# Odd mixer of a diffusion backbone step: another order of its input chunks, scan tasks at equal distances, and reciprocals cut into three pieces

## The chip, the cores and the metric

The kernel runs on one core of a Trainium2 chip. Its time is the device time of one execution in microseconds (us). A run is timed several times, and the median counts; one more execution is recorded by the profiler. TensorE multiplies matrices, VectorE and ScalarE work element by element, GpSimd does some products of blocks, and SyncE queues the loads.

## The reference

A step of a model with two layers on 384 tokens (128 context and 256 latent ones) of width 1024. Each layer is a half SwiGLU, a mixer and a half SwiGLU. The change is in the mixer of the odd layer, a gated linear recurrence in both directions with 8 heads of 128x128 state:

```python
def hgrn2_bidir(u, lb_l, s0, norm_g):
    q, zf, zb, v, g = jnp.split(u, [HG_KW, 2 * HG_KW, 3 * HG_KW, 3 * HG_KW + HG_VW], axis=-1)
    ...
    kf, gf = hgrn2_gates(heads_k(zf), ...)   # decays and keys, forward
    kb, gb = hgrn2_gates(heads_k(zb), ...)   # and backward
    o_f, s_f = gla_chunk_scan(q, kf, v, gf, s0[:, 0])
    o_b, s_b = gla_chunk_scan(rev(q), rev(kb), rev(v), rev(gb), s0[:, 1])
    o = o_f + rev(o_b)
    o = rms_norm(o, norm_g) * jax.nn.silu(g)
    return o.reshape(B, T, HG_VW), jnp.stack([s_f, s_b], axis=1)
# around it: u = modulated_norm(x) @ mix1_w_in, and x = x + gate * (result @ mix1_w_out)
```

## The kernel before

Weights come in **chunks** of 1024x256 (two DMAs each, two slots). ScalarE rounds a chunk into a high part (`split_hi`, L579), VectorE subtracts it from the raw weights to get the low part (`split_lo`, L852), and TensorE does three products for each product (`mm3`, L1285 to L1287). The odd mixer has 20 input chunks and 4 output chunks. An input chunk belongs to a **pair** of heads and is one of five parts: q, zf, zb, v, g. `HG_ORDER` says in which order they come. A chunk has eight **k steps** (k = 0 to 7) of six TensorE instructions.

The scan of a pair is ten **tasks**, which TensorE runs between k steps, at the places that a table gives (`HG_SLOTS`: chunk, then k, then pair and task):

- levels 0 to 6: TensorE does one group of products (L1625; ahead of level 0 the diagonal, L1618). ScalarE has to put the keys of the level together first (`join_keys`, L767). VectorE grows keys (L1173) and queries (L1181) and keeps the level's products (L1197). The next level on TensorE waits for the grown queries, for the joined keys, and for its bank, which VectorE's keeping frees.
- task 7 turns keys (L1633), and ScalarE copies them (L777).
- task 8 makes states (L1642), which ScalarE copies (L785) and VectorE passes on (L1208); meanwhile TensorE makes values (L1652, L1657), and then the carried part (L1665), which waits for VectorE.
- task 9 is the mean of squares (L1672); ScalarE takes the root (L801) and VectorE the reciprocal (L1222).

Then the result is multiplied by norm weight and gate, and split into high and low for the output product (ScalarE `y_hi` L809, VectorE `y_lo` L1228). TensorE begins the output product of the first six heads (L1285 with `yh`, in the chunks 20 and 21), and the last two heads follow.

All engines run their instructions in the order written. At the end of a chunk ScalarE copies the projection out of the banks (`copy_chunk`: q L731, z parts L735 and L736, v L725 and L726, g L733) and at once splits the chunk after the next (L579). Behind a z part come four more instructions that make decays (L750, L751). Only then does it come to the joins of tasks that stand in the next chunk. VectorE likewise begins each chunk with a `split_lo`. The line that makes this order on ScalarE is in `mix1`:

```python
for k, (pair, task) in slots.items():
    if task < LEVELS: join_keys(pair, task)
    elif k != 7 and task in after: after[task](pair)
if i < 20: copy_chunk(i)
for k, (pair, task) in slots.items():
    if task in after and k == 7: after[task](pair)
```

GpSimd multiplies the decays into block products (L561) and adds the keys (L564), which the diagonal needs.

Of the kernel before, what the change touches and what calls it, by code (L numbers as in the profile page):

```python
# [71 lines left out]
def shape_constants():  # L72
# [18 lines left out]
    for tt in range(2):  # L91
# [10 lines left out]
HG_ORDER = [(0, 0), (0, 1), (0, 2), (0, 3), (1, 0), (1, 1), (1, 2), (0, 4), (1, 3), (2, 0), (2, 1), (2, 2),  # L102
            (1, 4), (2, 3), (3, 0), (3, 1), (3, 2), (2, 4), (3, 3), (3, 4)]
HG_AT = {chunk: i for i, chunk in enumerate(HG_ORDER)}
HG_TASKS = [f"level{lv}" for lv in range(LEVELS)] + ["turn", "values", "mean"]
HG_SLOTS = {
# [6 lines left out]
}  # L113
MEAN_AT = {pair: i for i, slots in HG_SLOTS.items() for pair, task in slots.values() if task == 9}
# [11 lines left out]
def build(nc, x_prompt, x_sample, cache_k, cache_v, state_hgrn, c, c_ctx, ada_w, ada_b, norm_g,  # L126
# [5 lines left out]
    with ExitStack() as ctx:  # L132
# [85 lines left out]
        yh = at("yh", [P, HG_HEADS, T], F32R)  # L218
        yl = at("yl", [P, HG_HEADS, T], F32R)
# [6 lines left out]
        yt = [at("yt", [P, T]), rr]  # L226
# [68 lines left out]
        s_ga = sem("bank_read_by_scalar")  # L295
        s_ud = sem("o_summed")
# [6 lines left out]
        s_pl = sem("pool_step")  # L303
# [61 lines left out]

        def y_of(head):
            return yt[head % 2][:, :]
# [130 lines left out]
        def _(pool):  # L498
# [48 lines left out]
            steps = [0]  # L547

            def link(ins):

                steps[0] += 1
                ins.then_inc(s_pl, 1)
                pool.wait_ge(s_pl, steps[0])

            def block_products(pair):
                b = pair % 2
                for d in range(2):
                    pool.wait_ge(s_dec, 2 * pair + d + 1)
                    for lv in range(LEVELS):
                        t = block_total(pair, d, lv).rearrange("p (n two) -> p n two", two=2)  # L560
                        link(nc.gpsimd.tensor_tensor(block_total(pair, d, lv + 1), t[:, :, 0], t[:, :, 1], ALU.mult))  # L561
                if pair:
                    pool.wait_ge(s_gb, fill_no[pair - 1, "level5", 1] + 1)
                nc.gpsimd.tensor_tensor(ksum[:, :, :], hk[b][:, 0, :, :], hk[b][:, 1, :, :], ALU.add).then_inc(s_tot, 1)  # L564
# [9 lines left out]
        def _(act):  # L574
# [137 lines left out]
            def mix1(s):  # L712
                n0 = BASE[s]

                def copy_chunk(i):
# [6 lines left out]
                    if part == 4 and pair:  # L722
                        act.wait_ge(s_yo, 2 * pair)
# [80 lines left out]
                def y_hi(pair):  # L804

                    for h in range(2):
                        head = 2 * pair + h
                        act.wait_ge(s_oy, head + 1)
                        nc.scalar.activation(yh[:, head, :], y_of(2 * pair + h), ACT.Copy).then_inc(s_oh, 1)  # L809

                after = {7: turned, 8: summed, 9: rooted}
                for i in range(22):
                    slots = HG_SLOTS[i] if i in HG_SLOTS else {}
                    for k, (pair, task) in slots.items():
                        if task < LEVELS:
                            join_keys(pair, task)
                        elif k != 7 and task in after:
                            after[task](pair)
                    if i < 20:
# [4 lines left out]
                    for k, (pair, task) in slots.items():  # L824
                        if task == 9:
                            y_hi(pair)
# [14 lines left out]
        def _(dve):  # L841
# [305 lines left out]
            def mix1(s):  # L1147
# [18 lines left out]
                def grow_keys(pair, lv):  # L1166

                    dve.wait_ge(s_jk, 7 * pair + lv + 1)
                    if lv == 0:
                        dve.wait_ge(s_tot, pair + 1)  # L1170
# [30 lines left out]
                def pass_state(pair, h):  # L1201
# [3 lines left out]
                    dve.wait_ge(s_st0[b], 32 * (pair // 2 + 1))  # L1205
                    for d in range(2):
# [6 lines left out]
                def gate_o(pair, h):  # L1213
                    dve.wait_ge(s_osq, 2 * pair + h + 1)
# [551 lines left out]
```

## Time and profile before

| what | value |
|---|---|
| median of 3 runs | 1894.24 us |
| the three runs | 1889.66, 1894.24, 1894.31 us |
| the profiled execution: time, span of the core | 1890.31 us, 1888.6 us |
| TensorE busy over the span | 1765.3 us (93%) |
| VectorE, ScalarE, GpSimd busy | 1162.5, 664.9, 135.8 us |
| mean granted clock of TensorE | 0.952 of full speed |
| the odd mixer's stretch, 1240 to 1585 us: TensorE, VectorE, ScalarE busy | 302.85, 202.06, 148.21 us |

### The profile page before, as it was taken

The page shows a single profiled execution, that of the slowest core. Times are in us where ns is not written, and L with a number is a line of the kernel's source. Part 1 is how long each engine was busy: PE and PEld are TensorE (multiplying, and loading weights), DVE is VectorE, ACT ScalarE, POOL GpSimd, SP SyncE. Part 2 cuts the span into 40 slices and gives each one's busy share as a digit, 9 for nine tenths or more (in the row PEclk, how much of TensorE's full clock was granted, in tenths as well). Part 3 has the DMA queues.
Part 4 walks back from the last instruction along what each step waited for, and adds up shares of the span by engine and source line. Part 5 has one row for each costly group of instructions (what it writes and reads, how often), then busy time and mean ns, then how long its engine had stood idle before and what let it go on. Part 6 is the DMA issues. An engine that isn't in the chain of part 4 may idle for free.

```text
span 1888.6 us, 26791 instructions
## 1 busy us (share of the span) xinstructions
PE 1765.3 (93%) x9814; PEld 1634.4 (87%) x9814; DVE 1162.5 (62%) x2002; ACT 664.9 (35%) x872; POOL 135.8 (7%) x196
## 2 busy tenths in 40 slices
PE   6799999899999899999799999899898877999997
PEld 2799999677657899999799999868898877999996
DVE  2687876722322778876878886646657557853334
ACT  2334322412221543422443432243453434434322
POOL 0000000022000000000000000012110100000000
PEclk9899999999658999999899999999999988999999
DMA  9266655475102366655466655643222203644341
GB/s 323 83 181 184 184 162 166 142 232 164 39 1 68 107 184 187 186 160 166 122 184 188 184 161 167 183 140 103 81 86 75 93 28 90 189 124 132 109 127 64
DMA packets 349009, 262.05 MB, mean 139 GB/s; under 512 B 15257, under 2 KB 326802, under 8 KB 348946
## 3 DMA queue, kind: packets, MB, share of 16 engines
q1 hardware_dynamic: 325746, 191.45, 34.8%
q0 software_dynamic: 18432, 67.12, 11.2%
q10 hardware_dynamic: 4768, 2.62, 0.5%
q8 instruction: 42, 0.69, 0.2%
q14 instruction: 21, 0.17, 0.0%
HBM read 258.01 MB, written 3.15 MB: 138 GB/s over the span
## 4 chain that ended last, share of the span: by engine, by line
PE 86%; DVE 7%; issue 2%; SPq 2%; DMA 2%; ACT 1%; POOL 0%; ACTq 0%; DVEq 0%
PE bank L1285 24%; PE bank L1287 23%; PE bank L1286 23%; PE bank L1625 3%; PE bank L1314 2%; DVE xf L973 2%; PE bank L1583 1%; DMA ada<-in_ada_w 1%; PE bank L1303 1%; PE bank L1366 1%; DVE xl L981 1%; DVE rr L964 1%; PE bank L1561 1%; PE bank L1558 1%; PE bank L1384 1%
## 5 line engine op out<-in xcount | busy, mean ns | idle before, releaser
L852 DVE TENSOR_TENSOR w_lo<-w_raw,w_hi 128x2048 fp32r<-128x2048 f32 (+1 forms) x188 | 389.1, 2070 | 453.9 <-ACT w_hi L579 452.4
L1285 PE MATMUL bank<-xh,w_hi 128*128 128x384 f32 x1664 | 563.9, 339 | 0.3 <-issue 0.3
L1286 PE MATMUL bank<-xl,w_hi 128*128 128x384 f32 x1664 | 557.4, 335 | 0.0
L1287 PE MATMUL bank<-xh,w_lo 128*128 128x384 f32 x1664 | 557.4, 335 | 0.0
L579 ACT ACTIVATE w_hi<-w_raw 128x2048 fp32r<-128x2048 f32 (+1 forms) x188 | 325.6, 1732 | 335.7 <-PE bank L1287 301.5
L1285 PEld LDWEIGHTS bank<-xh,w_hi 128*128 128x128 f32 x1664 | 313.7, 189 | 3.4 <-issue 3.4
L1286 PEld LDWEIGHTS bank<-xl,w_hi 128*128 128x128 f32 x1664 | 313.8, 189 | 0.0
L1287 PEld LDWEIGHTS bank<-xh,w_lo 128*128 128x128 f32 x1664 | 313.3, 188 | 0.0
L875 DVE SCALAR_TENSOR_TENSOR acc<-ada,cond,acc 128x256 f32<-128x256 f32 x686 | 301.9, 482 | 10.5
L1285 PE MATMUL bank<-gg,w_hi 128*128 128x384 f32 x768 | 260.8, 340 | 1.2 <-DVE gg L1129 1.2
L1287 PE MATMUL bank<-gg,w_lo 128*128 128x384 f32 x768 | 259.6, 338 | 0.0
L1286 PE MATMUL bank<-gg,w_hi 128*128 128x384 f32 x768 | 259.3, 338 | 0.0
L513 POOL DMA_DIRECT2D ada<-in_ada_w x128 | 96.0, 751 | 1346.2 <-DVE acc L875 1035.6
L1285 PEld LDWEIGHTS bank<-gg,w_hi 128*128 128x128 f32 x768 | 144.2, 188 | 2.3 <-DVE gg L1129 1.4
L1286 PEld LDWEIGHTS bank<-gg,w_hi 128*128 128x128 f32 x768 | 144.3, 188 | 0.0
L1287 PEld LDWEIGHTS bank<-gg,w_lo 128*128 128x128 f32 x768 | 144.2, 188 | 0.0
L624 ACT ACTIVATE gg<-g_raw 128x384 f32 (+1 forms) x88 | 46.2, 526 | 251.9 <-DVE g_raw L1022 251.9
L621 ACT ACTIVATE silu_a<-bank 128x384 f32<-128x384 f32 x88 | 43.2, 491 | 200.1 <-PE bank L1287 189.9
L1380 PE MATMUL bank<-xh,w_hi 128*128 128x384 f32 x96 | 40.0, 417 | 26.6 <-ACT xh L610 26.6
L1314 PE MATMUL bank<-ada,cond 128*2 128x256 f32 x240 | 54.5, 379 | 4.9 <-DMA ada<-in_ada_w 2.9
L1033 DVE TENSOR_TENSOR gg<-g_raw,gg 128x384 f32 (+1 forms) x88 | 48.8, 554 | 15.2 <-ACT gg L624 15.2
L1625 PE MATMUL bank<-xf 128*128 128x128 f32 x192 | 31.3, 322 | 24.4 <-issue 21.1
(183 smaller groups left out, 1723.7 us busy)
## 6 DMA issues: line engine op xcount, KB each, us to landing
w_raw<-in_ffn_w SPq DMA_DIRECT2D x176, 512.0 KB, 5.0
ada<-in_ada_w POOLq DMA_DIRECT2D x128, 512.0 KB, 4.0
w_raw<-in_mix_w_in SPq DMA_DIRECT2D x56, 512.0 KB, 4.6
w_raw<-in_ffn_w SPq DMA_DIRECT2D x64, 384.0 KB, 3.5
w_raw<-in_ffn_w SPq DMA_DIRECT2D x64, 320.0 KB, 3.9
first_ada<-in_ada_w SPq DMA_DIRECT2D x8, 1024.0 KB, 13.3
w_raw<-in_mix_w_out SPq DMA_DIRECT2D x16, 512.0 KB, 5.6
bias<-in_na_rpb SPq DMA_DIRECT2D x16, 96.0 KB, 6.6
```

The lines of the kernel that those rows point to most:

```text
L513: pool.dma_start(ada[half][:, :, :], src[:, half * 4:half * 4 + 4, bass.ds(col, 256)]).then_inc(s_adaw[half], 16)
L579: nc.scalar.activation(w_hi[slot][:, 0:size], w_raw[slot][:, 0:size], ACT.Copy).then_inc(s_hi, 1)
L621: nc.scalar.activation(silu_a[slot][:, :], ps[2 * slot][:, 0:T], ACT.Silu).then_inc(s_sa, 1)
L624: nc.scalar.activation(gg[:, bass.ds(cc, 1), 0, :].rearrange("p a t -> p (a t)"), g_raw[slot][:, :], ACT.Copy).then_inc(s_gh, 1)
L852: nc.vector.tensor_tensor(w_lo[slot][:, 0:size], w_raw[slot][:, 0:size], w_hi[slot][:, 0:size].bitcast(F32), ALU.subtract).then_inc(s_lo, 1)
L875: ins = nc.vector.scalar_tensor_tensor(acc[:, cnd, :], ada[half][:, k, :], scalar, acc[:, cnd, :], ALU.mult, ALU.add)
L1033: nc.vector.tensor_tensor(gg[:, bass.ds(cc, 1), 1, :].rearrange("p a t -> p (a t)"), g_raw[slot][:, :], gg[:, bass.ds(cc, 1), 0, :].rearra ...
L1285: nc.tensor.matmul(out, ah, bh, start=first, stop=False)
L1286: nc.tensor.matmul(out, ah, bl, start=False, stop=False)
L1287: return nc.tensor.matmul(out, al, bh, start=False, stop=last)
L1314: last = nc.tensor.matmul(ps[7][0:2, 0:256], cond[:, k, :], ada[k // 4][:, k % 4, :], start=(k == 0), stop=(k == KT - 1))
L1625: last = nc.tensor.matmul(bank[:, cc * P:(cc + 1) * P], joint[lv % 2][:, h, cc * P:(cc + 1) * P], both_ways(qq, h, cc, lv), start=True, st ...
```

## The change

The chunks of the four gates (part 4) move to the end of the input chunks. The table of tasks is made by a formula: the 40 tasks stand 10/3 k steps apart, from chunk 3, k = 5, to chunk 19, k = 7. The reciprocal of a head is cut into three of 128 columns; each piece also multiplies the head's sum by norm weight and reciprocal, and the six pieces of a pair follow the levels 0 to 5 of the next pair (for the last pair all six follow its task 9). The gate is multiplied later, once its chunk is there (`gate_y`). The result has a tensor of its own for each head (`yn`). GpSimd adds the keys first, and multiplies block products level by level. The output chunks 20 and 21 take four heads first, then wait for two more.

```diff
+HG_ORDER = [(0, 0), (0, 1), (0, 2), (0, 3), (1, 0), (1, 1), (1, 2), (1, 3), (2, 0), (2, 1), (2, 2), (2, 3),
+            (3, 0), (3, 1), (3, 2), (0, 4), (3, 3), (1, 4), (2, 4), (3, 4)]
...
-    8: {2: (0, 9), 5: (1, 0), 7: (1, 1)}, 9: {3: (1, 2), 7: (1, 3)}, 10: {3: (1, 4), 7: (1, 5)},
...
+    for t in range(4 * len(HG_TASKS)):
+        eighth = 8 * 3 + 5 + 10 * t // 3
+        slots.setdefault(eighth // 8, {})[eighth % 8] = (t // len(HG_TASKS), t % len(HG_TASKS))
...
             def block_products(pair):
+                pool.wait_ge(s_dec, 2 * pair + 2)
                 if pair:
                     pool.wait_ge(s_gb, fill_no[pair - 1, "level5", 1] + 1)
+                nc.gpsimd.tensor_tensor(ksum[:, :, :], hk[b][:, 0, :, :], hk[b][:, 1, :, :], ALU.add).then_inc(s_ks, 1)
+                for lv in range(LEVELS):
+                    for d in range(2):
...
                     if part == 4 and pair:
-                        act.wait_ge(s_yo, 2 * pair)
+                        act.wait_ge(s_yg, 2 * pair)
...
+                    for pair in range(4):
+                        if i == HG_AT[pair, 4] + 1:
+                            y_hi(pair)
                     if i < 20:
                         copy_chunk(i)
...
-                def scale_y(pair, h):
-                    dve.wait_ge(s_ga, scalar_reads[fill_no[pair, "mean", h]])
-                    dve.wait_ge(s_yo, 2 * pair + h + 1)
-                    link(nc.vector.reciprocal(orr[h][:, :], orr[h][:, :]))
-                    nc.vector.tensor_tensor(y_of(2 * pair + h), y_of(2 * pair + h), orr[h][:, :], ALU.mult).then_inc(s_oy, 1)
...
+                def root_of(pair, h, c):
+                    rows = slice(c * P, (c + 1) * P)
+                    if c == 0:
+                        dve.wait_ge(s_ga, scalar_reads[fill_no[pair, "mean", h]])
+                    link(nc.vector.reciprocal(orr[h][:, rows], orr[h][:, rows]))
+                    ins = nc.vector.scalar_tensor_tensor(yn[:, 2 * pair + h, rows], ps[6 + h][:, rows], vt[:, V_HG:V_HG + 1],
+                                                         orr[h][:, rows], ALU.mult, ALU.mult)
...
+                def gate_y(pair):
                     dve.wait_ge(s_pj, pj0[s] + HG_AT[pair, 4] + 1)
+                    dve.wait_ge(s_yo, 2 * pair + 2)
+                    for h in range(2):
+                        y = yn[:, 2 * pair + h, :]
+                        nc.vector.tensor_tensor(y, y, sg[:, h, :], ALU.mult).then_inc(s_yg, 1)
...
+                        if pair and task < 2 * TB:
+                            root_of(pair - 1, task // TB, task % TB)
...
+                    elif task == 9 and pair == 3:
+                        for h in range(2):
+                            for c in range(TB):
+                                root_of(pair, h, c)
...
+                    for pair in range(3):
+                        if i == HG_AT[pair, 4] + 1:
+                            gate_y(pair)
                     if i in HG_SLOTS:
                         for pair, task in HG_SLOTS[i].values():
                             after_task(pair, task)
...
                     for pair in range(4):
...
+                        if i == HG_AT[pair, 4] + 1:
+                            y_lo(pair)
...
-                            pe.wait_ge(s_ol, 6)
+                            pe.wait_ge(s_ol, 4)
                         pe.wait_ge(s_lo, n0 + i + 1)
-                        out_products(i, heads, 0, 6, between)
+                        out_products(i, heads, 0, 4, between)
+                        pe.wait_ge(s_ol, 6)
+                        out_products(i, heads, 4, 6, between)
```

The new table places the tasks as follows (chunk and its part: k of each task, L0 to L6 the levels, T turn, S states and values, M mean):

| chunk | part | tasks | chunk | part | tasks |
|---|---|---|---|---|---|
| 3 | v, pair 0 | 5: L0 | 12 | q, pair 3 | 3: L1, 6: L2 |
| 4 | q, pair 1 | 0: L1, 3: L2, 7: L3 | 13 | zf, pair 3 | 1: L3, 5: L4 |
| 5 | zf, pair 1 | 2: L4, 5: L5 | 14 | zb, pair 3 | 0: L5, 3: L6, 7: T |
| 6 | zb, pair 1 | 1: L6, 4: T, 7: S | 15 | g, pair 0 | 2: S, 5: M |
| 7 | v, pair 1 | 3: M, 6: L0 of pair 1 | 16 | v, pair 3 | 1: L0 of pair 3, 4: L1, 7: L2 |
| 8 | q, pair 2 | 1: L1, 5: L2 | 17 | g, pair 1 | 3: L3, 6: L4 |
| 9 | zf, pair 2 | 0: L3, 3: L4, 7: L5 | 18 | g, pair 2 | 1: L5, 5: L6 |
| 10 | zb, pair 2 | 2: L6, 5: T | 19 | g, pair 3 | 0: T, 3: S, 7: M |
| 11 | v, pair 2 | 1: S, 4: M, 7: L0 of pair 2 | | | |

Three places show what moves. The first is ScalarE at level 5 of pair 2, whose join writes `ksum` from `hk_77`. Before, it stands behind the copies and the split (`w_hi`) at the end of a q chunk:

```order
L731 ACTIVATE hq_74<-bank 128x384 x2
L740 DMA st_91<-in_state_hgrn 128x2x128 x2
L579 ACTIVATE w_hi<-w_raw 128x2048
L767 ACTIVATE ksum<-hk_77 128x12x32 x2
L767 ACTIVATE xf<-hk_77 128x6x64 x2
```

With the change the same join stands behind the end of a zf chunk:

```order
L730 ACTIVATE hp_76<-bank 128x384
L731 ACTIVATE hk_78<-bank 128x384
...
L574 ACTIVATE w_hi<-w_raw 128x2048
L745 ACTIVATE hp_76<-hp_76,lb 128x384
L746 ACTIVATE hk_78<-hk_78,lb 128x384
L745 ACTIVATE hp_76<-hp_76,lb 128x384
L746 ACTIVATE hk_78<-hk_78,lb 128x384
L762 ACTIVATE ksum<-hk_77 128x12x32 x2
```

So the four decay instructions of pair 3 now stand ahead of this join as well.

The second place is VectorE behind level 1 of pair 1. Before, both whole reciprocals (`osq`) stand there, then a split, and then the next level:

```order
L1197 COPY_PREDICATED amat_87<-same,bank 128x384
L1222 RECIPROCAL osq_94<-osq_94 128x384
L1223 TENSOR_TENSOR yt<-yt,osq_94 128x384
L1222 RECIPROCAL osq_95<-osq_95 128x384
L1223 TENSOR_TENSOR rr<-rr,osq_95 128x384
L852 TENSOR_TENSOR w_lo<-w_raw,w_hi 128x2048
L1173 TENSOR_TENSOR hk_78<-hk_78,tots_84 128x96x4
```

With the change one piece follows the level:

```order
L1194 COPY_PREDICATED amat_87<-same,bank 128x384
L1215 RECIPROCAL osq_94<-osq_94 128x128
L1216 SCALAR_TENSOR_TENSOR yn<-bank,vt,osq_94 128x128
L1170 TENSOR_TENSOR hk_78<-hk_78,tots_84 128x96x4
```

The third place is VectorE at the end of the mixer, from the state pass of pair 3 (`st_93`). Before:

```order
L1208 SCALAR_TENSOR_TENSOR st_93<-st_91,tots_85,bank 128x128
L1216 SCALAR_TENSOR_TENSOR yt<-bank,vt,xf 128x384
L1216 SCALAR_TENSOR_TENSOR rr<-bank,vt,xf 128x384
L1222 RECIPROCAL osq_94<-osq_94 128x384
...
L1228 TENSOR_TENSOR yl<-yt,yh 128x384
L1228 TENSOR_TENSOR yl<-rr,yh 128x384
L1000 TENSOR_SCALAR hgate<-prm 128x16
```

With the change (`yl` at first is that of pair 2, then that of pair 3):

```order
L1206 SCALAR_TENSOR_TENSOR st_93<-st_91,tots_85,bank 128x128
L1215 RECIPROCAL osq_94<-osq_94 128x128
L1216 SCALAR_TENSOR_TENSOR yn<-bank,vt,osq_94 128x128
...
L1215 RECIPROCAL osq_95<-osq_95 128x128
L1216 SCALAR_TENSOR_TENSOR yn<-bank,vt,osq_95 128x128
L1232 TENSOR_TENSOR yl<-yn,yh 128x384 x2
L847 TENSOR_TENSOR w_lo<-w_raw,w_hi 128x2048
L1226 TENSOR_TENSOR yn<-yn,xf 128x384 x2
L1232 TENSOR_TENSOR yl<-yn,yh 128x384 x2
```

The low part of pair 2 now stands behind all six pieces of pair 3.

## Rows read from the trace of the kernel before

**Rows 1.** TensorE's waits, 1240 to 1585 us: us in total, times, longest

```profile
PE bank L1625 <- issue: 21.1, 5, 6.7
PE bank L1285 <- DVE yl L1228: 7.4, 1, 7.4
PE bank L1285 <- issue: 3.6, 2, 3.3
```

**Rows 2.** Timeline of TensorE: start, us, instruction, idle before it

```profile
1364.99 2.90 PE L1625 MATMUL bank<-xf 128*128 128x128 f32 x12 [5.64 <-issue]
```

**Rows 3.** Chain that ended last, pairs 0 and 1: start, us, what

```profile
1335.27 1.78 PE bank L1642 x16
...
1339.29 0.89 PE bank L1665 x8
...
1372.10 1.34 PE bank L1625 x12
...
1377.61 1.34 PE bank L1625 x12
```

**Rows 4.** Timelines of ScalarE and TensorE behind a v, a q and a zf chunk

```profile
1282.68 0.60 ACT L725 ACTIVATE hv<-bank 128x512 f32<-128x512 f32 x1 [6.96 <-PE bank L1287]
1285.24 0.99 ACT L767 ACTIVATE xf<-hk 128x384 f32<-128x384 f32 x2
1301.38 0.49 ACT L731 ACTIVATE hq<-bank 128x384 f32<-128x384 f32 x1 [3.96 <-PE bank L1287]
1304.16 0.93 ACT L767 ACTIVATE ksum<-hk 128x384 f32<-128x384 f32 x2
1313.73 0.49 ACT L735 ACTIVATE hp<-bank 128x384 f32<-128x384 f32 x1 [1.66 <-PE bank L1287]
1319.24 0.94 ACT L767 ACTIVATE xf<-hk 128x384 f32<-128x384 f32 x2
1320.28 1.58 PE L1625 MATMUL bank<-xf 128*128 128x128 f32 x12 [1.08 <-issue]
```

**Rows 5.** Groups of VectorE and ScalarE: busy us, mean ns, idle before

```profile
L1197 DVE COPY_PREDICATED amat<-same,bank 128x384 f32<-128x384 uint8 x56 | 33.1, 591 | 2.9
L1173 DVE TENSOR_TENSOR hk<-hk,tots 128x384 f32<-128x384 f32 x48 | 25.0, 561 | 1.4 <-ACT xf L767 1.4
L1222 DVE RECIPROCAL osq<-osq 128x384 f32<-128x384 f32 x8 | 20.3, 2544 | 3.2 <-ACT osq L801 3.2
L1208 DVE SCALAR_TENSOR_TENSOR st<-st,tots,bank 128x128 f32<-128x128 f32 x16 | 4.6, 344 | 24.8 <-ACT ktok L785 24.8
L1137 DVE RECIPROCAL srec<-ssum 128x1 f32<-128x1 f32 x24 | 3.7, 154 | 1.5 <-ACT prob L686 1.5
L785 ACT ACTIVATE ktok<-bank 128x256 f32<-128x256 f32 x8 | 2.7, 389 | 3.9 <-PE bank L1642 3.9
```

**Rows 6.** Timeline of TensorE at the first level, then the chain behind it

```profile
1290.97 2.31 PE L1625 MATMUL bank<-xf 128*128 128x128 f32 x12 [3.09 <-DVE amat L1189]
1297.79 1.45 PE bank L1625 x12
```

**Rows 7.** Chain that ended last, end of the mixer

```profile
1543.62 0.59 ACT osq L801
1544.23 2.56 DVE osq L1222
...
1551.64 0.69 PE bank L1285
...
1555.96 1.93 ACT w_hi L579
1557.98 2.29 DVE w_lo L852
```

**Rows 8.** Timeline of ScalarE: a table load and the roots behind it

```profile
1482.62 1.28 ACT L801 ACT_TABLE_LOAD   x1 [2.38 <-issue]
1483.92 1.05 ACT L801 ACTIVATE osq<-bank,lb 128x384 f32<-128x384 f32 x2
```

More of the change, by code:

```diff
@@ L295, in build @@
         s_ga = sem("bank_read_by_scalar")
+        s_ks = sem("keys_summed")
+        s_yg = sem("o_gated")
         s_ud = sem("o_summed")
@@ L546, in _ @@
                     window(i - 3)
[L547 to L553, printed above, removed]
             def block_products(pair):
                 b = pair % 2
[L557 to L561, printed above, removed]
+                pool.wait_ge(s_dec, 2 * pair + 2)
                 if pair:
                     pool.wait_ge(s_gb, fill_no[pair - 1, "level5", 1] + 1)
-                nc.gpsimd.tensor_tensor(ksum[:, :, :], hk[b][:, 0, :, :], hk[b][:, 1, :, :], ALU.add).then_inc(s_tot, 1)
+                nc.gpsimd.tensor_tensor(ksum[:, :, :], hk[b][:, 0, :, :], hk[b][:, 1, :, :], ALU.add).then_inc(s_ks, 1)
+                for lv in range(LEVELS):
+                    for d in range(2):
+                        t = block_total(pair, d, lv).rearrange("p (n two) -> p n two", two=2)
+                        ins = nc.gpsimd.tensor_tensor(block_total(pair, d, lv + 1), t[:, :, 0], t[:, :, 1], ALU.mult)
+                    ins.then_inc(s_tot, 1)
+                    pool.wait_ge(s_tot, LEVELS * pair + lv + 1)
             for s in range(2, n_stages):
@@ L1168, in grow_keys @@
                     dve.wait_ge(s_jk, 7 * pair + lv + 1)
-                    if lv == 0:
-                        dve.wait_ge(s_tot, pair + 1)
+                    if lv:
+                        dve.wait_ge(s_tot, LEVELS * pair + lv)
+                    else:
+                        dve.wait_ge(s_ks, pair + 1)
                     for d in range(2):
@@ L1243, in after_task @@
                             pass_state(pair, h)
-                        for h in range(2):
-                            gate_o(pair, h)
                         if pair < 3:
                             start_pair(pair + 1)
+                    elif task == 9 and pair == 3:
+                        for h in range(2):
+                            for c in range(TB):
+                                root_of(pair, h, c)
                 copy_rows(s, 0)
@@ L1259, in mix1 @@
                             after_task(pair, task)
+                    if i == 3:
+                        ada_step(s, i)
+                    if i == 20:
+                        gate_y(3)
                     for pair in range(4):
-                        if i == MEAN_AT[pair]:
-                            for h in range(2):
-                                scale_y(pair, h)
-                        if i == min(MEAN_AT[pair] + 1, 21):
-                            for h in range(2):
-                                y_lo(pair, h)
+                        if i == HG_AT[pair, 4] + 1:
+                            y_lo(pair)
                 out_projection(s, n0 + 20, n_pairs[s])
```

44 lines of the change are left out of this document (18 added, 26 removed), and 6 rows, old and new, of the table HG_SLOTS.

## The prediction

> **What bounds the kernel now.** I began with the busy shares and the chain that ended last: TensorE is the bound almost everywhere, so the change is worth what TensorE's idle time and its clock in the odd mixer are worth. Hence the waits of TensorE in 1240 to 1585 us came next [rows 1]. The reader is to see 21.1 us in front of levels, five waits, in front of which the profile names nobody; 7.4 us for the last low part; 3.3 us (the longest of 3.6) in the output product; and one more of 3.09 at the first level [rows 6]. Together 34.9 us.
>
> Then I asked what ends them. Three of the five level waits (5.64 is one [rows 2], three make 19.0) stand where VectorE does two whole reciprocals of 2.54 us [rows 5]; until their results are there, ScalarE in turn waits with the next join behind it. The other two are 1.08 us each, and the timeline shows whose they are [rows 4]: ScalarE starts copying a zf chunk at 1313.73, and its next join starts at 1319.24, 5.51 later, because the split and four decay instructions stand between; the level starts at 1320.28, 1.04 behind the join's start. Behind a q chunk the same distance is 1304.16 - 1301.38 = 2.78, behind a v chunk 1285.24 - 1282.68 = 2.56. So a level can't start earlier than about 6.6 us after the end of a z chunk, 3.85 after a q chunk, 3.6 after a v chunk (distance + 1.04, and 0.04 from the chunk's end to the copy). A g chunk is copied in one part too; I take it like v.
>
> TensorE's own pace: level to level with four k steps between takes 1377.61 - 1372.10 = 5.51, of which the level is 1.34 [rows 3]; a k step is thus 1.04 us.
>
> Last, the clock. Behind a long wait the matmuls are slower: the level at 1290.97 took 2.31 instead of 1.34, and level and three k steps took 1297.79 - 1290.97 = 6.82 instead of 4.46, that is 2.36 more [rows 6]. At the end, two k steps took 1555.96 - 1551.64 = 4.32 instead of 2.08, 2.2 more [rows 7]. The six waits over 3 us cost 13.6 us together in this way (these two are the first and the last; 2.27 each); the two of 1.08 cost 0.27 each. Sum 14.1.
>
> **The change, part by part.**
>
> *What goes.* All these waits: the reciprocals leave the place behind level 1, the first level no longer meets VectorE busy, the two zf waits move, and the end moves. 34.9 + 14.1 = **49.0 us**, if nothing takes their place.
>
> *New waits for joins.* The old table has levels at k = 2 or later, or k = 7; the new one puts eight where ScalarE is still behind the previous chunk. The wait is the distance above less the k steps done, 1.04 x (k + 1), and less a level of 1.34 that stands at k = 7 of the chunk before:
> chunk 4, k 0, after v: 3.6 - 1.0 = 2.6;
> chunk 6, k 1, after zf: 6.6 - 2.1 = 4.5;
> chunk 8, k 1, after v: 1.5;
> chunk 9, k 0, after q: 2.8;
> chunk 10, k 2, after zf, a level before it: 6.6 - 3.1 - 1.3 = 2.1;
> chunk 13, k 1, after q: 1.8;
> chunk 14, k 0, after zf: 5.5;
> chunk 18, k 1, after g: 1.5.
> Sum **22.3 us**. The other levels come late enough (chunk 5, k 2: 3.85 - 3.1 - 1.3 is below nothing).
>
> *New waits around the states.* Task 8 of pair 0 stands at k = 7 of a zb chunk, so ScalarE copies the states only behind splits and decays, 5.55 after the chunk's end, then 0.39 for a copy and 2 x 0.34 for VectorE's pass [rows 5]: 6.6. TensorE reaches the carried part after 1339.29 - 1335.27 = 4.02 [rows 3]: wait 2.6. In chunk 11 (k 1) it has two k steps more: 0.5. In chunk 15 the copy of the turned keys waits in the same way behind chunk 14's decays: 2.0. Sum **5.1 us**.
>
> *VectorE.* A level costs it 4 x 0.56 + 2 x 0.59 = 3.4 [rows 5]. A piece: a reciprocal of one column takes 0.154, of 384 columns 2.54, so 128 lie between a third, 0.85, and a third and a whole fixed part, 1.0; I take 0.95, the straight line. With the product over 128 columns (0.34, the nearest row) a piece is 1.3. Level and piece make 4.7, plus a share of 0.9 of the 2.29 us split [rows 7], against 4.8 that TensorE takes from task to task (10/3 k steps and a level). Eighteen levels carry a piece. VectorE falls 0.8 behind per level and has about 2.5 of room (a level needs only the queries and the first keep of the one before), and each of TensorE's waits above lets it catch up; so only pair 3, whose levels sit behind g chunks, waits: 1.2 us (bounds 0 and 3). In chunk 16, split, `gate_y`, keys and diagonal stand in line before level 0: ScalarE's split starts 0.7 behind the chunk (2.6 less the 1.9 of the split), VectorE's 2.0 after that [rows 7], then 2.29 + 2 x 0.56 + 2 x 0.56 + 0.56, less overlaps: 7.5 after the chunk, where TensorE arrives after 2.1 + 1.34. Of that 4.0, 0.9 are paid today as well at each level 0: 3.1 more. Sum **4.3 us**.
>
> *The end.* The last pair has no next levels. Its roots stand at k = 7 of chunk 19, so ScalarE does them behind the copy of the last gate and a split (2.6 together, as behind a v chunk) and a table load. The row shows 1.28 for the load, and the root starts 0.02 behind it [rows 8]. The Trainium skill's page "ScalarE: Activation LUTs", section "What ACT_TABLE_LOAD costs", counts 2.66 us for a switch, with a drain of 1.38; here no drain shows, so the measurement decides, and by the page the wait below would be 1.4 longer. VectorE begins 0.61 after the root's start [rows 7]: 4.5 after the chunk. Six pieces are 7.7, and the low part of pair 2, which chunk 20 needs for its heads 4 and 5, stands behind them, 1.0 more: 13.2. TensorE has the mean (1.3) and four k steps (4.2) in front: wait **7.8 us**, in the place of 7.4. I name it the largest of the new waits.
>
> *Hidden.* GpSimd's new order: the sum of keys comes earlier, the products are needed later than today; were that cover gone, a level would wait about 3 us once per pair. `gate_y` is 1.1 per pair on VectorE, in the lines above for pair 0, in the slack for others. Four table loads of 1.28 us fewer on ScalarE: they stand before a wait for TensorE, so nothing is gained.
>
> *The clock again.* Four new waits are over 3 us in one piece (4.5, 5.5, 4.0, 7.8): 4 x 2.27 = **9.1 us**. Five are between 2 and 2.8. The rows on both sides are 1.08 us, which cost 0.27, and 3.09, which cost 2.36: between 1.4 and 11.4 for the five. I take 0.9 each, **4.5 us**, as they lie nearer to the upper one but a shorter gap leaves more work around it.
>
> Sum: 22.3 + 5.1 + 4.3 + 7.8 + 9.1 + 4.5 = 53.1 new, 49.0 old: +4.1. From the profiled execution's own 1890.31 (span 1888.6 and 1.7 around it) that is 1894.4. That execution lies with the lowest of the three runs, 3.9 below their median; runs of the change will scatter alike, so I say **1895 us**: no change that can be told. A measurement of this kernel tells 0.3%, 5.7 us, from no change.
>
> **The rivals.**
> *Faster, the clock holds.* If the clock falls only behind waits as long as the three reciprocal ones (over 5 us), two of the new waits cost 4.5 and nothing else is lost: +4.1 - 4.6 - 4.5 = -5.0, and with VectorE's 4.3 also hidden -9: 1884. Against it: 3.09 and the 3.3 were enough before. 0.13.
> *Faster, the end is cheaper.* If the root and the pieces of pair 3 overlap with the output product so far that the 7.8 and their clock go, 10 less: 1884. Against it: the order of VectorE's instructions. 0.07.
> *Slower, VectorE becomes the bound.* If a piece costs 1.7 instead of 1.3 (it reads a bank of TensorE's and waits for its own reciprocal), each of eighteen levels loses 0.4, 7 in all, and the end 2.4: 1903. It decides from 1.5 us per piece on. For it: VectorE has no room in these levels; against it: the measured widths. 0.16.
> *Slower, the clock falls at every wait over 1.5 us.* Eight waits at 2.27 instead of 4.5 in all: +13 above the forecast at most, 1901 as a middle. For it: the level behind 3.09 us was as slow as that behind 6.7. 0.16.
>
> **How the numbers follow.** Forecast 0.48. Faster by over 0.3%: 0.13 + 0.07 = 0.20; slower: 0.32; same: 0.48. The range goes from 1885 to 1904: the lower end is the clock that holds, the upper VectorE's bound; the forecast's own range is 1889 to 1899.
>
> **What would show it.** Right: no wait behind level 1; waits of TensorE in front of levels of about 4.5 (chunk 6) and 5.5 us (chunk 14), each ended by a ScalarE join that follows decays; 7 to 8 us in the output product ended by the low part; sum of waits in the mixer 37 to 42 against 34.9. Pieces of 0.95 us. Wrong: a sum below 30; joins that end before TensorE arrives; a granted clock near full speed throughout the mixer; waits ended by VectorE's keeps in pairs 1 and 2.

## The result and the profile after

The changed kernel takes 1903.0 us (median of 5, 1901.1 to 1904.8); the kernel before 1894.3 in the same comparison (1889.7 to 1896.1). The ratio is 1.0050, 95% interval 1.0034 to 1.0065: slower by half a per cent, some 8.7 us. The forecast was 1895 and no change that can be told; the time lies in the stated range (1885 to 1904), 8 us above the forecast and outside the forecast's own range of 1889 to 1899. The execution profiled took 1901.07 us (span 1899.3).

TensorE's waits, 1240 to 1590 us of the changed kernel, which answer to [rows 1]: us in total, times, longest.

```profile
PE bank L1636 <- issue: 21.7, 8, 5.5
PE bank L1296 <- DVE yl L1232: 7.7, 1, 7.7
PE bank L1636 <- DVE amat L1186: 5.1, 2, 4.0
...
PE bank L1676 <- DVE st L1206: 3.1, 2, 2.6
PE bank L1653 <- ACT ktok L772: 2.3, 1, 2.3
...
PE bank L1636 <- DVE amat L1194: 0.5, 1, 0.5
```

Where the old kernel had five waits in front of levels, three of them 5.6 to 6.7 us long (L1625 there, L1636 here), the new one has eight of 1.5 to 5.5 us that sum to nearly the same; the wait at the end stays as long. The waits for the states and the turned keys are new, and so is one of 4.0 us at pair 3's first level; the one at pair 0's first level went from 3.09 to 1.02. These rows sum to 40.3 us (40.29 from the single waits), against 34.9 before [rows 1, 6].

What stands ahead of such a level is read from ScalarE, here around the end of chunk 13, a zf chunk (it answers to [rows 4]). Columns as there.

```profile
1443.39 0.51 ACT L731 ACTIVATE hk<-bank 128x384 f32<-128x384 f32 x1
1443.76 1.93 ACT L574 ACTIVATE w_hi<-w_raw 128x2048 fp32r<-128x2048 f32 x1
1445.56 0.73 ACT L745 ACTIVATE hp<-hp,lb 128x384 f32<-128x384 f32 x1
...
1447.77 0.94 ACT L762 ACTIVATE ksum<-hk 128x384 f32<-128x384 f32 x2
```

The copy of the bank, the split (L574), the decays, and only then the join (L762) for a level that TensorE wanted at the first k step of chunk 14. It got it after 5.53 us of idling:

```profile
1448.81 2.90 PE L1636 MATMUL bank<-xf,ksum 128*128 128x128 f32 x12 [5.53 <-issue]
```

The end answers to [rows 7]. VectorE's timeline:

```profile
1544.34 0.95 DVE L1215 RECIPROCAL osq<-osq 128x128 f32<-128x128 f32 x1 [10.87 <-ACT osq L796]
1545.33 0.35 DVE L1216 SCALAR_TENSOR_TENSOR yn<-bank,vt,osq 128x128 f32<-128x128 f32 x1
...
1551.83 1.02 DVE L1232 TENSOR_TENSOR yl<-yn,yh 128x384 fp32r<-128x384 f32 x2
1552.76 2.28 DVE L847 TENSOR_TENSOR w_lo<-w_raw,w_hi 128x2048 fp32r<-128x2048 f32 x1
```

Six pieces of 1.25 us from start to start, then the low part of pair 2 (L1232), on which TensorE waits 7.68 us, then the split of the weights.

The clock, in stretches of 8 us behind the eight waits of 2 us and more (4.50, 2.60, 2.80, 2.11, 5.53, 2.27, 4.04, 7.68). Columns: the stretch, its length, TensorE busy (instructions), granted clock, DMA share, GB/s.

```profile
1321.20:1329.20 8.00, 8.00 (x44) 0.79 0.42 133
1338.20:1346.20 8.00, 8.00 (x49) 0.79 0.12 35
1371.20:1379.20 8.00, 7.98 (x45) 0.79 0.41 132
1389.60:1397.60 8.00, 8.00 (x44) 0.80 0.41 133
1448.80:1456.80 8.00, 7.99 (x38) 0.66 0.42 135
1467.90:1475.90 8.00, 8.00 (x52) 0.79 0.42 139
1488.70:1496.70 8.00, 8.00 (x55) 0.81 0.25 85
1552.90:1560.90 8.00, 8.00 (x36) 0.76 0.39 131
```

A mean below 1.00 says that TensorE was at the lower of its two clock levels for a part of the 8 us; a mean of 0.79 is a loss of 8 x 0.21 = 1.7 us of work. The eight lose 14.5 us. Behind the waits of 1.54 to 1.88 us the clock stayed at 1.00.

Where the time went: call the stretch from the first product of chunk 3 to the first of chunk 22 the mixer. It took 1561.72 - 1273.74 = 288.0 us before and 1571.32 - 1274.78 = 296.5 after, 8.6 more; waits are 5.4 of it.

### The profile page after: what moved, and what is told of

Its sections match the earlier page's. It is cut to its first block, busy times and chain, and to the rows that moved or that the text cites. A ratio compares the mean times of both kernels' runs of the same rounds, so it can differ in the third digit from the quotient of the medians.

```text
span 1899.3 us, 26828 instructions
## 1 busy us (share of the span) xinstructions
PE 1770.2 (93%) x9814; PEld 1637.8 (86%) x9814; DVE 1169.2 (62%) x2034; ACT 660.7 (35%) x869; POOL 139.8 (7%) x196
## 4 chain that ended last, share of the span: by engine, by line
PE 85%; DVE 7%; issue 3%; ACT 2%; SPq 2%; DMA 1%; POOL 0%; DVEq 0%; POOLq 0%; ACTq 0%
PE bank L1296 23%; PE bank L1298 23%; PE bank L1297 23%; PE bank L1636 2%; PE bank L1325 2%; DVE xf L968 1%; PE bank L1594 1%; PE bank L1314 1%; DMA ada<-in_ada_w 1%; PE bank L1377 1%; ACT w_hi L574 1%; DVE rr L959 1%; PE bank L1572 1%; PE bank L1569 1%; SPq L410 1%
## 5 line engine op out<-in xcount | busy, mean ns | idle before, releaser
L574 ACT ACTIVATE w_hi<-w_raw 128x2048 fp32r<-128x2048 f32 (+1 forms) x188 | 325.6, 1732 | 341.1 <-PE bank L1298 306.6
L1296 PEld LDWEIGHTS bank<-xh,w_hi 128*128 128x128 f32 x1664 | 314.0, 189 | 3.5 <-issue 3.4
L1298 PE MATMUL bank<-gg,w_lo 128*128 128x384 f32 x768 | 259.6, 338 | 0.0
L1391 PE MATMUL bank<-xh,w_hi 128*128 128x384 f32 x96 | 40.3, 420 | 26.2 <-ACT xh L605 26.2
L1391 PEld LDWEIGHTS bank<-xh,w_hi 128*128 128x128 f32 x96 | 22.5, 234 | 35.4 <-issue 25.6
```

The source lines that it names most:

```text
L574: nc.scalar.activation(w_hi[slot][:, 0:size], w_raw[slot][:, 0:size], ACT.Copy).then_inc(s_hi, 1)
L1296: nc.tensor.matmul(out, ah, bh, start=first, stop=False)
L1298: return nc.tensor.matmul(out, al, bh, start=False, stop=last)
L1391: nc.tensor.matmul(out, w, xh[:, k, :], start=(k == 0 and w is ws[e][0]), stop=False)
```

## The experiments

My theory A was that the loss is made of the waits for joins, which ScalarE does behind the end of a chunk, and of the clock that falls behind each wait of some 2 us. The rivals were VectorE as the real bound (B), an end that pair 3 bounds anyway (C), a low clock that has another cause (D), pieces that bring nothing (E), and a clock that doesn't fall every time (F).

Times are medians, each beside the kernel before on the same chip. There it took 1894.2 us for four runs (the waits filled, whole reciprocals, the joins ahead, the first edit of the end), 1892.2 for four (the changed kernel again, VectorE's split behind, the second edit of the end, all of it) and 1892.5 for three (the kernel before again, all of it without the early states, whole reciprocals in that). The mixer's stretch and its waits are from the one profiled execution of each run; its waits leave out the one in front of chunk 22, which every kernel has.

### The changed kernel again, and the kernel before again

> The changed kernel once more, without an edit, on the chip of these runs. Theory A (a wait of 2 to 3 us costs about 2 us of clock each time): the same granted clock behind the waits of 2.80, 2.11 and 2.27 us as in its first trace (0.57 to 0.67), 1900 to 1905 us. Rival F (behind waits of this length the clock falls in some executions and holds in others, as in the runs with whole reciprocals and with the early low part, where 2.80 and 2.11 left it at 1.00): another pattern of falls, and runs that scatter by some 2 us for each, 1896 to 1905 us.

> The kernel before once more, for a second trace of it. Theory G (the execution profiled first is 3.9 us below the median because the work ahead of the mixer, which the change doesn't touch, took some 3 us less in it than it mostly takes): the mixer's stretch, chunk 3 to chunk 22, takes 288 us again (286 to 290), and chunk 3 starts at 1275 to 1279 us, where it started at 1273.7. Rival H (its mixer was the lucky part): a stretch of 290 us or more.

The changed kernel: 1901.0 us, ratio 1.0044 (1.0029 to 1.0060). Its waits are the same to 0.1 us, 40.29 in sum; its mixer took 293.7 us, not 296.5. Four of its eight stretches behind the same waits, here 2.61, 2.80, 2.12 and 5.54 us:

```profile
1339.80:1347.80 8.00, 7.99 (x49) 0.79 0.12 35
1372.90:1380.90 8.00, 7.98 (x54) 1.00 0.39 132
1389.70:1397.70 8.00, 7.96 (x54) 1.00 0.45 133
1447.40:1455.40 8.00, 7.97 (x38) 0.65 0.42 135
```

So rival F holds: behind the same wait the clock fell in one execution and held in the other, and the mixer differs by 2.9 us for it. By all eight stretches this execution lost 11.4 us to the clock.

The kernel before: 1893.7 us, ratio 1.0004 (0.9983 to 1.0025). Chunk 3 starts here:

```profile
1277.46 0.39 PE L1285 MATMUL bank<-w_hi,xh 128*128 128x256 f32 x1
...
1564.12 0.66 PE L1285 MATMUL bank<-yh,w_hi 128*128 128x384 f32 x1 [3.11 <-DVE x L1005]
```

That is 3.7 us later than in the trace that the prediction used (1273.74), and the mixer takes 1564.12 - 1277.46 = 286.7. Theory G holds in the main: the low execution was 5.1 us shorter than this one, 3.7 of it ahead of the mixer and 2.7 behind it, in code that the change doesn't touch, while its mixer was 1.3 longer. In all traces of this study chunk 3 starts between 1273.2 and 1279.2. Over two traces each, the mixer costs (296.5 + 293.7)/2 - (288.0 + 286.7)/2 = 7.8 us more.

The same stretches of 8 us in the old kernel, behind its six waits over 3 us, lose 12.4 us in the first trace and 11.7 in the second. In the second the clock held behind 3.08 us, and was low behind 5.63:

```profile
1294.70:1302.70 8.00, 8.00 (x50) 1.00 0.15 50
1367.20:1375.20 8.00, 7.99 (x38) 0.70 0.41 131
```

### The waits filled

```diff
+FILL = {(0, 6): 19, (1, 3): 11, (1, 6): 8, (2, 5): 24, (2, 8): 8}
+def keep_busy(bank, count):
+    for _ in range(count):
+        nc.tensor.matmul(bank[:, 0:P], cst[:, C_MEANH:C_MEANH + P], ident, start=True, stop=True)
...
+if (pair, task) in FILL:
+    keep_busy(next_bank(pair, HG_TASKS[task], 0), FILL[pair, task])
...
```

> The changed kernel, with products of constants (128 columns, about 0.21 us each) that nobody reads put into the eight waits of 2 us and more, so many that each is filled up to its last 0.4 us or so: 19 in the wait of 4.50, 10 in 2.60, 11 in 2.80, 8 in 2.11, 24 in 5.53, 8 in 2.27, 16 in 4.04, 34 in 7.68. It computes the same outputs. Theory A (TensorE's clock falls behind each wait of 2 us and more and costs about 2 us each time): the waits stay as long in time, but the level or product behind them takes its usual time: 8 x 2.1 = 17 us less, 1886 us (1881 to 1891). As the prediction priced it (2.27 behind the four long ones, 0.9 behind the four shorter): 12.7 less, 1890 us. Rival D (the slow stretches behind waits are not due to the idle time, but to other work at that moment): no change, 1900 to 1905 us.

1891.1 us, 10 to 12 less than the changed kernel's 1901.0 and 1903.0, though TensorE does 130 products more. The mixer: 285.4 us. The row of that stretch, with the clock near its end:

```profile
1278.37:1563.81 285.44, 268.20 (x1880) 1.00 0.25 77
```

and TensorE at the wait that had been 2.80 us:

```profile
1368.74 2.62 PE L1690 MATMUL bank<-cst 128*128 128x128 f32 x22
1371.71 1.57 PE L1636 MATMUL bank<-xf,ksum 128*128 128x128 f32 x12 [0.35 <-issue]
```

(Each of the products counts as two instructions.) The level behind it takes 1.57 where it took 1.88, and the k steps keep their pace. So the low clock is due to the idle time, and rival D is refuted. One of the eight waits was not filled, the one for the turned keys in chunk 15; its products themselves waited for ScalarE's copy, and the clock held behind it all the same, as it did behind the same wait in the run with whole reciprocals:

```profile
1462.62 2.05 PE L1690 MATMUL bank<-cst 128*128 128x128 f32 x16 [2.18 <-ACT ktok L772]
```

These products came on top of the wait and took 1.9 us (the next product starts at 1464.50). The mixer is 8.2 to 11.1 us shorter (285.4 against 293.7 and 296.5), so the low clock costs some 10 to 13 us of it. That is nearer to the prediction's 12.7 for these waits than to theory A's 17.

### Whole reciprocals in the new order

```diff
-                        if pair and task < 2 * TB:
-                            root_of(pair - 1, task // TB, task % TB)
+                        if pair and task < 2:
+                            root_of(pair - 1, task, 0)
...
-                    rows = slice(c * P, (c + 1) * P)
+                    rows = slice(0, T)
```

> The changed kernel, but the root of each head is inverted and multiplied whole (384 columns) behind levels 0 and 1 of the next pair, not in three pieces over three levels each. Theory A (VectorE has about 2.5 us of room in a level, so a whole one of about 3.1 us on top of a level's 3.4 doesn't fit twice in a row): waits of 1 to 3 us come before levels 1 to 3 of pairs 1 to 3, and low clock behind some: 3 to 12 us more, less 1 at the end: 1904 to 1914 us. Rival E (the new waits for joins give VectorE all the room it needs, so that the pieces bring nothing): 1899 to 1904 us.

1899.7 us, mixer 293.3, waits 41.2: rival E. Cutting the reciprocals brought nothing that can be told in the changed kernel. Two waits for VectorE in front of levels came or grew (1.29 us, and 1.44 in place of 0.50), as theory A has it, but only two, and the wait at the end fell from 7.68 to 6.43. Elsewhere VectorE has time for whole ones; that TensorE's waits for joins give it this time is borne out by the last run below.

### The joins ahead, then VectorE's split behind

```diff
+                    if ahead(i + 1):
+                        join_keys(*ahead(i + 1))
                     if i < 20:
                         copy_chunk(i)
```

> The changed kernel, but the join of a chunk's first task is given to ScalarE ahead of the copy of the chunk before, wherever that task is a level at k 0 to 2. Theory A (what stands ahead of the join on ScalarE makes the wait, and the clock falls behind waits from about 2 us on): the eight join waits (1.88, 4.50, 1.59, 2.80, 2.11, 1.77, 5.53, 1.54, together 21.7 us) go, and with them the low clock behind the four of over 2 us, about 2 us each; some 3 us come back as waits for VectorE. About 1903 - 27 = 1876 us (1869 to 1884). Rival B (VectorE, with GpSimd beside it, has no room and is the real bound): the waits come back in front of the same levels, put down to VectorE's keys or keeps, at least half of them; 1888 to 1903 us.

1891.1 us: less than half of what theory A expected, and inside the rival's numbers. The eight waits went, but the mixer's waits fell from 40.3 to 32.0 only: 13.4 us came back in other places, most of them put down to VectorE's keeping. VectorE's timeline at the same chunk 14 shows what came next, and two rows of TensorE:

```profile
1434.68 0.35 DVE L1223 SCALAR_TENSOR_TENSOR yn<-bank,vt,osq 128x128 f32<-128x128 f32 x1
1437.42 2.29 DVE L854 TENSOR_TENSOR w_lo<-w_raw,w_hi 128x2048 fp32r<-128x2048 f32 x1 [2.40 <-ACT w_hi L574]
1439.63 1.02 DVE L1177 TENSOR_TENSOR hk<-hk,tots 128x384 f32<-128x384 f32 x2
...
1441.51 1.26 DVE L1201 COPY_PREDICATED amat<-same,bank 128x384 f32<-128x384 uint8 x2
```

```profile
1433.53 1.50 PE L1643 MATMUL bank<-xf,ksum 128*128 128x128 f32 x12
1442.23 2.90 PE L1643 MATMUL bank<-xf 128*128 128x128 f32 x12 [4.07 <-DVE amat L1201]
```

The level at k 0 now starts without a wait (1433.53). But VectorE's order begins the chunk with its split (L854), for which it idles 2.40 us until ScalarE has split, and the keys and the keeping of that level stand behind it. The next level pays: 4.07 us. VectorE was not full there, it waited. So theory A saw only half of it: both engines have the split ahead of the level's work. The next run moves VectorE's too.

```diff
-                    if 0 < i <= 20:
+                    if 0 < i <= 20 and not late:
                         next_lo(n0 + i - 1)
...
                             after_task(pair, task)
+                            if late:
+                                next_lo(n0 + i - 1)
+                                late = False
```

> The kernel with joins ahead, and VectorE's low part of the weights stands behind a chunk's first task, not ahead of it, in the chunks where the join was put ahead. Theory A2 (at a chunk's start both engines have the split of the next weights in their order ahead of the level's work; with the joins ahead, VectorE's split, which waits for ScalarE's, was next: the waits of 4.07, 2.25, 1.76, 1.76, 1.24, 1.15 and 0.53 us of the run before): these go, and two falls of the clock of about 2 us: 1891 - 16 = 1875 us (1869 to 1882). Rival B (VectorE has no room in these levels whatever its order): less than a third of that, 1885 to 1893 us.

1874.3 us, ratio 0.9897 (0.9882 to 0.9913); mixer 268.7, waits 19.9. Theory A2's time holds to a microsecond, in part by luck: of the 4.07 us, 2.53 stayed and 1.09 came new elsewhere, while the wait at pair 3's first level, which A2 had not named, fell from 4.71 to 1.75. Rival B is refuted. Against the changed kernel, 20.4 us of waiting and about 27 us in all went with an order of instructions on two engines.

### The end

```diff
                         for pair, task in HG_SLOTS[i].values():
+                            if (pair, task) == (3, 9):
+                                y_lo(2)
                             after_task(pair, task)
```

> The changed kernel, but VectorE does the low part of pair 2 ahead of the six root pieces of pair 3, not behind them. Theory A (the end's wait is the low part queued behind the pieces): the wait of 7.68 us in the output product goes and the low clock behind it, about 2.2: 1903 - 9.9 = 1893 us (1890 to 1897). Rival C (the end is bound by pair 3's own gates, so that the wait only moves behind head 5 or to the first residual): a new wait of 5 to 9 us a little later; 1899 to 1904 us.

1900.8 us: no gain (the changed kernel: 1903.0 and 1901.0). VectorE and TensorE:

```profile
1546.84 0.35 DVE L1216 SCALAR_TENSOR_TENSOR yn<-bank,vt,osq 128x128 f32<-128x128 f32 x1
1547.11 2.28 DVE L847 TENSOR_TENSOR w_lo<-w_raw,w_hi 128x2048 fp32r<-128x2048 f32 x1
```

```profile
1549.44 0.69 PE L1298 MATMUL bank<-yh,w_hi 128*128 128x384 f32 x1 [6.84 <-DVE w_lo L847]
```

The wait moved as in rival C, but its cause is another: chunk 21's weights, whose low part stood behind the same pieces. With that split ahead of the pieces as well, since the roots of pair 3 move to the next chunk's place, behind its `next_lo`:

```diff
                     elif task == 9 and pair == 3:
-                        for h in range(2):
-                            for c in range(TB):
-                                root_of(pair, h, c)
+                        y_lo(2)
...
                     if i == 20:
+                        for h in range(2):
+                            for c in range(TB):
+                                root_of(3, h, c)
                         gate_y(3)
```

> The changed kernel, but at the end VectorE does the low part of pair 2 ahead of pair 3's root pieces, and the low part of the weights of chunk 21 ahead of them too (in the run with the first alone, this split, queued behind the pieces, took over: a wait of 6.84 in place of 7.68). Theory A: the wait ahead of chunk 20's heads 4 and 5 goes, and one of about 2.5 us for pair 3's low part comes before the last two heads: 5 us less waiting and perhaps 2 of clock, 1894 to 1898 us. Rival C (the sum of VectorE's work behind the last root decides, whatever its order): the waits at the end still sum to over 6 us; 1899 to 1904 us.

1890.6 us, 10.4 less than the changed kernel beside it (1901.0), and more than theory A's 1894 to 1898: the 2.5 us that it expected for pair 3's low part did not come in full. In the traces the mixer is 6.8 shorter (286.8 against 293.7), and the end's one wait is

```profile
1557.15 0.45 PE L1297 MATMUL bank<-yh,w_hi 128*128 128x384 f32 x1 [0.89 <-DVE yl L1232]
```

behind which the clock stays up. The other 3.6 us of the difference are not in the mixer; I take them for scatter, which is not shown.

### All of it

```diff
-                    next_hi(n)
+                    early()
+                    next_hi(n)
...
+                        if 7 in slots and slots[7][1] in (7, 8):
+                            after[slots[7][1]](slots[7][0])
...
+                                if at == 1 and i == HG_AT[done, 4] + 1:
+                                    gate_y(done)
```

> The two edits before this one together (joins ahead and VectorE's split behind the first task; the end in the new order), and two more: ScalarE copies a state or a turned key of k 7 ahead of the split and the decays (2.60 and 2.27 us of waits), and VectorE's gate of a pair stands behind the first task of its chunk (the 4 us ahead of pair 3's first level). Theory A2: against the changed kernel all of its waits but some 10 us go, and the clock stays up but for one or two stretches: 1903 - 30 - 12 = 1861 us (1854 to 1870). Rival B: VectorE's own work then bounds each level, waits of over 20 us stay: 1872 us or more.

1865.6 us, ratio 0.9853 (0.9837 to 0.9868), 14.6 us of waits. The early states have a price of their own at pair 1's first level:

```profile
1336.09 0.60 ACT L747 ACTIVATE hk<-hk,lb 128x384 f32<-128x384 f32 x1
...
1336.83 2.53 POOL L553 TENSOR_TENSOR ksum<-hk 128x768 f32<-128x768 f32 x1 [48.11 <-ACT hk L747]
```

```profile
1339.41 0.82 PE L1646 MATMUL bank<-hq,ksum 128*128 128x128 f32 x5 [1.17 <-POOL ksum L553]
...
1345.50 2.90 PE L1653 MATMUL bank<-xf 128*128 128x128 f32 x12 [4.48 <-DVE amat L1197]
```

Pair 1's decays end late, so GpSimd's sum of keys and all behind it come late. Without the early states:

```diff
-                        if 7 in slots and slots[7][1] in (7, 8):
+                        if 7 in slots and slots[7][1] == 7:
```

> The kernel with all four edits, less a half of the third: ScalarE copies the turned keys of chunk 14 ahead of the split and the decays, but the states of chunk 6 again behind them. With the states ahead, pair 1's decays came so late that its first level waited 1.17 us for GpSimd's sum of keys and 4.48 for VectorE's diagonal. Theory A2: these 5.7 us and the fall of the clock behind them (2.5) go, the states' 2.60 and its 1.7 come back: 4 us less, 1862 us (1858 to 1865). Rival B (GpSimd and VectorE get into each other's way there in any order): the first level of pair 1 waits all the same, 1865 to 1870 us.

1860.3 us, ratio 0.9827 (0.9806 to 0.9849): the fastest kernel here, 1.7% below the one before. Mixer 254.5, waits 11.5, and the clock stayed up over all of it. The states' wait of 2.60 us is back, and pair 1's first level no longer waits, so this run's rival B is refuted. With whole reciprocals in it, by the edit of the earlier run with them:

> The kernel of the run beside it (e9), but each head's root is inverted and multiplied whole, behind levels 0 and 1 of the next pair. Theory A2 (in the changed kernel the pieces bring nothing, because TensorE waits for joins anyway; with these waits gone, VectorE's work behind a level is what bounds it, and a whole one of about 3.1 us on top of 3.4 doesn't fit): 2 x 3 levels that wait 1 to 2.5 us, and some clock: 1862 + 6 to 16 us, 1868 to 1878. Rival E (VectorE has room for the whole ones too): within 3 us of the run beside it.

1865.4 us, 5.1 more; mixer 259.6. That is between the two expectations: here the pieces do bring something (the four runs of each don't overlap: up to 1862.4, and from 1863.5). TensorE's waits for VectorE's keeping in front of levels, in this run and then in the run beside it:

```profile
PE bank L1651 <- DVE amat L1205: 7.6, 5, 3.1
```

```profile
PE bank L1653 <- DVE amat L1205: 3.1, 3, 1.5
```

## Why the prediction came out 8 us low, step by step

The mechanism was right, and its signs came: 4.50 and 5.53 us in front of the levels of chunks 6 and 14, behind joins that follow decays, 7.68 us for the low part, 40.3 us of waits in all. Four sizes were too low: the base by 3.9, the clock by 1.4, chunk 16 by 0.9 and GpSimd's order by 1.0. That the time still lies in the stated range is luck: its upper end, 1904, came from VectorE as the bound, which the runs refute.

**The base.** The sum was made against the profiled execution (1890.31) and then rounded to 1895, though that execution lay 3.9 us below the median. The second trace of the kernel before shows that this was scatter outside the mixer. On the median, the same +4.1 is 1898.3. This is one half of the miss.

**The waits that go, 34.9,** went. **The new joins, 22.3:** the eight measured 1.88, 4.50, 1.59, 2.80, 2.11, 1.77, 5.53 and 1.54, sum 21.7; the worst of the eight is off by 0.7 (chunk 4). The cause is shown: put ahead, they wait no more. **States, 5.1:** 2.60, 0.46, 2.27, sum 5.3. **VectorE, 4.3:** 4.04 in chunk 16, as worked out, but the 0.9 taken off as paid at each level 0 anyway was wrong: a first level takes the same 2.23 us behind a wait and without one (the two rows in the paragraph on the clock), so its own slowness comes on top of the wait. The other term was 0.50 in place of 1.2. **GpSimd's new order** was put at nothing; but TensorE waited 1.02 us for VectorE at pair 0's first level. As the trace reads, VectorE was late there because GpSimd's sum of keys took 3.16 us beside VectorE's products (1.85 before); no run tried it without:

```profile
1277.79 3.16 POOL L553 TENSOR_TENSOR ksum<-hk 128x768 f32<-128x768 f32 x1
1281.05 2.20 DVE L1170 TENSOR_TENSOR hk<-hk,hp 128x384 f32<-128x384 f32 x2 [1.82 <-POOL ksum L553]
```

**The end, 7.8** (7.7 by its own terms, 13.2 - 1.3 - 4.2): 7.68. There the table load took

```profile
1542.43 1.28 ACT L796 ACT_TABLE_LOAD   x1
1543.73 1.05 ACT L796 ACTIVATE osq<-bank,lb 128x384 f32<-128x384 f32 x2
```

with the root 0.02 behind it, as in [rows 8]. The 2.66 us that the Trainium skill gives ("ScalarE: Activation LUTs", section "What ACT_TABLE_LOAD costs") would have made the wait 1.4 longer; the measurement stands. Three table loads fell away in the mixer (11 before, 8 after), not four. In all, waits grew by 5.4, where the prediction had 39.5 - 34.9 = 4.6.

**The clock.** New, forecast 9.1 + 4.5 = 13.6: 14.5 and 11.4 in two traces. The parts were off both ways. The four long waits cost 7.8 and 8.0, not 9.1. Those between 2 and 2.8 cost 1.7 us each or nothing, not 0.9: all four in the first trace, two of four in the second. Old, forecast 14.1: 12.4 and 11.7, all behind the six waits over 3 us, 2.0 on the mean; behind the two of 1.08 the clock stayed at 1.00 in both traces, so their 0.27 was not the clock. The step that failed here is "2.27 each". Of its two sources, the 2.36 of [rows 6] compared a pair's first level with other levels. A first level is slower at full clock too. Here are one of the kernel before that did not wait and, from its second trace, the very level of [rows 6], with the clock at 1.00:

```profile
1349.34 2.23 PE L1625 MATMUL bank<-xf 128*128 128x128 f32 x12
```

```profile
1294.68 2.23 PE L1625 MATMUL bank<-xf 128*128 128x128 f32 x12 [3.08 <-DVE amat L1189]
```

So some 0.7 of the 2.36 (2.23 less the 1.50 of another level) was not the clock; by the granted clock the wait of 3.09 cost 1.7. By the means over two traces, clock adds 0.9 where the prediction took 0.5 off.

Together the mixer grew by 7.8, forecast 4.1: waits 0.8 more than forecast, clock 1.4 more, and 1.5 us besides. Of these, 0.4 is the wait in front of chunk 22 (3.83 us in both traces after, 3.82 and 3.11 before), and about 1.1 is TensorE's own busy time less what the clock cost (237.4 and 237.7 us after, 236.4 and 236.5 before); why that grew stays open. The mixer's 3.7 and 3.9 for the base make 7.6 of the 8 us.

**The rivals.** "The clock falls at every wait over 1.5 us" is refuted as it was put (nothing fell behind 1.54 to 1.89 us in either trace), though its time, 1901, is near what was measured. "VectorE becomes the bound" is refuted for the changed kernel, though its time was 1903: a piece takes 1.25 us, and whole reciprocals cost no more. "The clock holds" and "the end is cheaper" did not come. (By its own terms the first of these two comes to 1890.3 - 5.0 = 1885, and to 1881 with VectorE's 4.3, not to 1884.)

**What the change was worth.** Even distances put eight levels where both engines are behind a chunk's split, and that gave back all that the old waits had cost. With the order mended, the changed kernel is 32 us faster than the kernel before (1860.3 against 1892.5). How much of that the old table would have had from the same edits was not tried, nor the new order of the chunks by itself.

## What to carry to other kernels

When tasks are spread evenly over a loop, look at what each engine has in its program order at the loop's seam: a task that is early for one engine stands behind the seam's work on every other. Move that work on all engines that have it, since mending one only shows the next. Build a forecast on the median and not on the one profiled execution. Price low clock from the granted clock behind every wait, not from the pace of two places, which can be slow for a reason of their own.

## What the runs showed of the hardware

- The granted clock behind one and the same wait isn't one number. 2.80 and 2.11 us left it at 0.79 and 0.80 over the next 8 us in one execution, and 2.80 and 2.12 at 1.00 in the next; 3.08 us left it at 1.00 in the second trace of before, 3.09 at 0.79 in the first. In the traces of this study (the filled run aside) it was low behind every wait of TensorE in the mixer of 3.2 us and more (behind 3.10 in the run with whole reciprocals in the fastest kernel too), behind 16 of 30 between 2.1 and 2.8, and below 1.9 us with no longer wait close by only twice: behind 1.75 (joins and split mended), and once behind 1.64 and 1.09 that follow each other (whole reciprocals in the fastest kernel). The Trainium skill ("TensorE: Matmul & The Clock Gate", "Part 1: The HAM clock gate") says that the moment at which the clock rises after a kernel's start varies from run to run of one kernel. Here it is the fall behind a wait that varies, 0.79 against 1.00.
- Products that nobody reads, put in a wait, paid for themselves: 130 of them made the kernel 10 to 12 us faster (1891.1 against 1901.0 and 1903.0).
- VectorE and GpSimd stop each other here. In the run with all edits VectorE's first product of 128x768 took 0.96 us; GpSimd's sum of keys, begun 0.11 us behind it, took 2.53 (1.81 in the other runs, where these products come later); and VectorE's second product, begun meanwhile, took 2.58 and ended at 1340.18, 0.82 behind the sum. The Trainium skill's page "SBUF — State Buffer", section "SBUF: two separate sides", says that the two share a port that one of them holds for a whole instruction; these numbers fit. VectorE's two rows:

```profile
1336.72 0.96 DVE L1162 TENSOR_TENSOR xf<-hq,hp 128x768 f32<-128x768 f32 x1 [9.11 <-ACT hk L747]
1337.60 2.58 DVE L1163 TENSOR_TENSOR xf<-hq,hp 128x768 f32<-128x768 f32 x1
```

- One of 29 runs of the kernel before took 1856.4 us, 1.7% less than any other. Its mean granted clock was 0.970, that of the other 28 was 0.943 to 0.953. There is no trace of it, and why its clock was higher stays open.
